# Cached keys and values of one group per slab in 16 KB pieces, and where the end copies are issued

## The chip, the cores and the metric

One Trainium2 chip, all eight cores, one launch. The time is that of the slowest core in microseconds of device time. All data are float32.

## The reference

One inference step of one decoder layer, for a prompt of 256 tokens and for 8 sequences that each append 4 tokens to a cache of 2048. What matters here:

```
h = x @ w_in                                   # q, k, v of mixer A, of three groups of mixer B, two gates
A: window 128, 16 query heads on 2 kv heads, sink logit
B: three groups (window 128, step 1), (512, 4), (2048, 16), 8 heads each, combined by their softmax sums
mix = (sig(g_a) * (oa @ w_oa) + sig(g_b) * (ob @ w_ob)) @ w_out
x1 = LN(ALPHA*x + mix);  y = LN(ALPHA*x1 + (silu(x1 @ w_gate) * (x1 @ w_up)) @ w_ffn_out)
# a new token t of a sample reads cached rows n*step + t of a group, n = 0..127, keys and values
# returned too: every cache moved on by 4 rows (kv_all[:, 4:])
```

The shift by four rows touches whole caches: 508 rows of 1024 floats for group 2, 2044 for group 3, per sequence.

## The kernel before

Core c computes the prompt's tokens c, c+8, ... and the c-th sample sequence, 36 tokens in all; every core reads all weights, in some 256 MB of loads.

**The stream.** SyncE loads 125 chunks in order through a ring of six slots `raw[0..5]`, 128 partitions by 16 KB each. `STREAM` lists the first 42: 34 chunks of the input projection (`w_pairs`, `w_gates`, `w_kvqa`), then `G_GATE + 2` and `G_GATE + 3` with the two cache chunks between them; then 6 merge chunks, 8 of `w_out` (from chunk 48), 44 of the first FFN matrix (from 56) and the second one's, the last five smaller. For chunk c SyncE waits until `chunk_used` is c - 5 (the chunk six places back is used), TensorE waits for `raw_in`. TensorE has the attention's small steps between the chunks' matmuls (`between`): the sample logits after half of the third chunk of `G_GATE + 2`, the sample's values after half of the third chunk of `G_GATE + 3`.

**The cache rows.** Groups 2 and 3 need, of every 4 or 16 cache rows, the first four: 127 x 4 rows that are at the same time a part of the shifted cache to be returned. They are therefore loaded once and stored again from SBUF. Chunk 34 (`C_KEYS`) holds the keys of both groups, chunk 40 (`C_VALUES`) the values of both: `load_kept(c, kv)`, pieces of 2048 bytes at a stride of 4096 in DRAM, split by `SPREAD` into partitions 0 to 111 and 112 to 126. `turned_keys` transposes the keys on TensorE, VectorE copies them to `KT23`; `cached_values` reads the values out of the ring slot. `store_kept` on GpSimd stores each chunk once it has landed; the slot is loaded again only when SyncE has seen `kept_out` at 64 or 128.

**The copies.** What is left of the shift goes DRAM to DRAM in 18 `PIECES`: all of cache a and c1, and 16 pieces of group 3 with 16 runs of 24,576 bytes each (384 KB). GpSimd issues ten of them when `chunk_used` reaches the values of `SHIFT_AT`, and the last eight when chunk `CHUNKS - 3` has landed; it then waits for all copies and stores. Its other work stands in the order of its program: small copies of queries (QBD, QAS), the stores of new keys and values (kvb, kva), the LNR load.

**The end.** The last matmuls of the second FFN matrix, then a LayerNorm on VectorE (with a square root on ScalarE), and SyncE stores Y in two halves and waits for them.

Of the kernel before, what the change touches and what calls it, by code (L numbers as in the profile page):

```python
# [24 lines left out]
P = 128  # L25
# [3 lines left out]
DB, DS = 8, 4  # L29
# [18 lines left out]
W = 512  # L48
# [14 lines left out]
G_V1Q1, G_Q2K1, G_V3K3, G_V2K2, G_Q3QA, G_KVQA, G_GATE = range(7)  # L63
G_CK, G_CV = 10, 11
PAIRS = [("k", C_VB, "q", C_QB), ("q", C_QB + W, "k", C_KB), ("k", C_VB + 2 * W, "k", C_KB + 2 * W),
# [9 lines left out]
    + [(g, k) for g in ORDER[4:8] for k in range(4)] \  # L75
    + [(G_GATE + 2, k) for k in range(2)] + [(G_CK, 0)] + [(G_GATE + 2, k) for k in range(2, 4)] \
    + [(G_GATE + 3, k) for k in range(3)] + [(G_CV, 0), (G_GATE + 3, 3)]
USED = {g: STREAM.index((g, 3)) + 1 for g in ORDER}
C_KEYS, C_VALUES = STREAM.index((G_CK, 0)), STREAM.index((G_CV, 0))
USED_CK, USED_CV = C_KEYS + 1, C_VALUES + 1  # L80
COPIED = {g: n + 1 for n, g in enumerate(ORDER)}
# [12 lines left out]


S_NEW = P
S_B2 = S_NEW + BG * DS
# [8 lines left out]
SPREAD = ((0, 112), (112, NG))  # L106
KEPT_IN = {C_KEYS: 4, C_VALUES: 6}

# [3 lines left out]
PIECES = [("ca", 16, 1984, 0, 1984), ("c1", 16, 7936, 0, 7936)] + C3_RUNS  # L112
SHIFT_AT = (16, 18, 20, 22, 25, 28, 42, 44, 46, 48)

# [62 lines left out]
def build(nc, a, o):  # L177
# [3 lines left out]
    with ExitStack() as ctx:  # L181
# [44 lines left out]
        KVAN = place("KVAN", [P, 2, WA])  # L226
        X2N = place("X2N", [P, W])
        TT = place("TT", [P, 8, W])
        SA = place("SA", [P, 4, SEQ])
# [56 lines left out]
        tz_out, kv_out, copy_out, y_out = sem("tz_out"), sem("kv_out"), sem("copy_out"), sem("y_out")  # L286
        kept_out = sem("kept_out")

# [19 lines left out]
        def landed(c):  # L308

            return 16 * sum(KEPT_IN.get(n, 1) for n in range(c % RING, c + 1, RING))  # L310

        def kept_rows(flat, g, kv, p):

            n, rows = (DS * NG, DS) if g == 0 else (16 * NG, 16)
            base = 0 if g == 0 else 12 * 1024
            return flat[base:base + n * 1024].rearrange("(n t v e) -> n t v e", t=rows, v=2, e=W)[p, 0:DS, kv]

        def kept(c):

            return raw[c % RING][:, :].rearrange("p (g t e) -> p g t e", g=2, t=DS)  # L320

# [23 lines left out]
        def _(sp):  # L345
# [7 lines left out]

            def load_kept(c, kv):

                for g, name in enumerate(("c2", "c3")):
                    for first, last in SPREAD:
                        p = slice(first, last)
                        sp.dma_start(kept(c)[p, g], kept_rows(a[name], g, kv, p)).then_inc(raw_in[c % RING], 16)
                    if kv:  # L360
                        sp.dma_start(kept(c)[NG:P, g], a["cv23"][g, 0:1]).then_inc(raw_in[c % RING], 16)

            xa = a["xa"].rearrange("(m k) (q s) t e -> m (k q) (s t) e", k=2, s=2)
            for c in range(CHUNKS):
# [7 lines left out]
                if c in (C_KEYS, C_VALUES):  # L372
                    load_kept(c, int(c == C_VALUES))
                    continue
                dst = raw[c % RING][:, :]
                pair = dst.rearrange("p (k e) -> p k e", k=2)
# [20 lines left out]
                sp.dma_start(dst, src).then_inc(raw_in[c % RING], 16)  # L397
            for b in range(2):
                sp.wait_ge(y_done, b + 1)
                sp.dma_start(o["y"][b], Y[0:M + T, b, :]).then_inc(y_out, 16)  # L400
            sp.wait_ge(y_out, 32)


        @block.gpsimd
        def _(pool):
# [17 lines left out]

            def shift_piece(name, runs, step, first, n):

                src, dst = (bass.AP(t.tensor, t.offset + first, [[step, runs], [1, n]]) for t in (a[name], o["new_" + name]))
                pool.dma_start(dst, src).then_inc(copy_out, 16)  # L427

            def shift(first, last):

                for n, c in enumerate(SHIFT_AT):
                    if first <= c < last:
                        pool.wait_ge(chunk_used, c)
                        shift_piece(*PIECES[n])

            def store_kept(c, kv):

                pool.wait_ge(raw_in[c % RING], landed(c))
                for g, name in enumerate(("c2", "c3")):
                    for first, last in SPREAD:  # L440
                        p = slice(first, last)
                        pool.dma_start(kept_rows(o["new_" + name], g, kv, p), kept(c)[p, g]).then_inc(kept_out, 16)

# [27 lines left out]

            shift(shifted, USED[G_KVQA])
            pool.wait_ge(own_copied, COPIED[G_KVQA])
# [325 lines left out]
        def _(pe):  # L799
# [9 lines left out]
            def chunk(c):  # L809
                pe.wait_ge(raw_in[c % RING], landed(c))  # L810
                return raw[c % RING]

# [109 lines left out]

            def turned_keys(keys):

                for n in range(2 * DS):
                    job(8 + n, [(slice(P * pair, P * pair + NG), keys[0:NG, n // DS, n % DS, P * pair:P * pair + P], slice(0, NG))
                                for pair in range(4)])

# [74 lines left out]
            for c, (g, k) in enumerate(STREAM):  # L1003
                if g in (G_CK, G_CV):
                    chunk(c)
                    if g == G_CK:
                        turned_keys(kept(c))
                        continue
                    for n in range(2):
                        ins = cached_values(n, kept(c))  # L1010
                    ins.then_inc(chunk_used, 1)
                    continue
# [11 lines left out]
                for j in range(4):  # L1024
# [264 lines left out]
```

## Time and profile before

| | |
|---|---|
| time, median of 3 runs | 851.62 us (849.53 to 860.03) |
| profiled execution: time | 848.97 us |
| span of its slowest core (core 5) | 847.1 us (the others 835.8 to 844.9) |
| TensorE busy | 79% of the span |
| VectorE, ScalarE, GpSimd busy | 7%, 5%, 5% |
| bytes moved by core 5's DMA engines | 270.68 MB, mean 320 GB/s |
| granted TensorE clock, core 5 | 0.917 of full speed |

The span runs from the first to the last instruction of a core; the time is some 2 us longer. Busy shares are means over stages with different limits. A window's DMA share is the mean busy share of the core's 16 DMA engines, and can read a little over 1.

### The profile page before, as it was taken

What the parts mean: (1) busy time and instruction counts of PE and PEld (TensorE: products, weight loads), DVE (VectorE), ACT (ScalarE), POOL (GpSimd) and SP (SyncE); (2) the same over time, 40 slices, a digit from 0 to 9 for tenths busy, and PEclk for the clock granted to TensorE, in tenths of its full rate; (3) what the DMA queues carried; (4) which work ended last, traced back from release to release, by engine and by line L of the source; (5) the groups of instructions that cost most, each with busy time, mean ns of one, the idle gap of its engine ahead of it and who ended that gap; (6) DMA issues with size and microseconds to landing.
All of it is one profiled execution on the core that took longest, in us unless ns stands there. A gap on an engine that the chain in (4) does not pass through costs nothing.

```text
span 847.1 us, 6186 instructions; the slowest of 8 cores (835.8 to 847.1 us)
## 1 busy us (share of the span) xinstructions
PE 669.5 (79%) x2772; PEld 244.0 (29%) x2772; DVE 58.9 (7%) x167; ACT 39.9 (5%) x78; POOL 40.1 (5%) x87
## 2 busy tenths in 40 slices
PE   3999999697899999988879777757668677577680
PEld 0233333232344557333222222212222223222220
DVE  0010001010014210010020000000000000000001
ACT  0002000000002100000101000000000000000000
POOL 2006000000003010000000000000000000000010
PEclk9999999999899986999989998999998999988995
DMA  8999999999999799999999999999999999999986
GB/s 264 334 320 301 325 333 335 285 320 312 339 244 324 272 273 334 296 310 326 342 347 343 346 333 342 345 347 341 344 343 342 347 337 344 341 347 342 340 275 149
DMA packets 30566, 270.68 MB, mean 320 GB/s; under 512 B 7593, under 2 KB 9796, under 8 KB 14008
## 3 DMA queue, kind: packets, MB, share of 16 engines
q1 hardware_dynamic: 22972, 256.29, 91.3%
q0 software_dynamic: 3440, 13.98, 5.7%
q10 hardware_dynamic: 4128, 0.02, 0.3%
q8 instruction: 22, 0.36, 0.2%
q14 instruction: 4, 0.03, 0.0%
HBM read 265.11 MB, written 12.09 MB: 327 GB/s over the span
## 4 chain that ended last, share of the span: by engine, by line
DMA 55%; PE 41%; DVE 2%; issue 0%; SPq 0%
PE bank L801 40%; DMA raw<-in_w_f 38%; DMA raw<-in_w_pairs 10%; DMA raw<-in_w_out 8%; PE bank L804 1%; DVE U L778 0%; DVE X L785 0%; DVE STATS L767 0%; DVE KT L694 0%; DVE Y L785 0%; DVE SA L678 0%; SPq L367 0%; DVE MV L769 0%; DVE VAR L774 0%; DVE KT L693 0%
## 5 line engine op out<-in xcount | busy, mean ns | idle before, releaser
L801 PE MATMUL bank<-raw,X1T 128*64 128x512 f32 x704 | 182.2, 666 | 68.5 <-DMA raw<-in_w_f 68.4
L801 PE MATMUL bank<-raw,XA 128*64 128x512 f32 (+3 forms) x480 | 167.8, 578 | 22.5 <-DMA raw<-in_w_pairs 22.5
L801 PE MATMUL bank<-raw,XQ 128*64 128x512 f32 x416 | 135.7, 665 | 8.5 <-DMA raw<-in_w_pairs 8.5
L801 PE MATMUL bank<-raw,HT 128*64 128x512 f32 x352 | 91.4, 666 | 38.4 <-DMA raw<-in_w_f 38.4
L801 PEld LDWEIGHTS bank<-raw,X1T 128*64 128x64 f32 x704 | 51.7, 151 | 190.8 <-DMA raw<-in_w_f 96.6
L801 PEld LDWEIGHTS bank<-raw,XA 128*64 128x64 f32 (+1 forms) x480 | 56.6, 160 | 123.7 <-issue 97.4
L801 PEld LDWEIGHTS bank<-raw,HT 128*64 128x64 f32 x352 | 31.0, 151 | 97.7 <-issue 96.7
L801 PEld LDWEIGHTS bank<-raw,XQ 128*64 128x64 f32 x416 | 33.4, 149 | 71.7 <-issue 59.9
L801 PE MATMUL bank<-raw,MIXT 128*64 128x512 f32 x128 | 33.0, 656 | 11.7 <-DMA raw<-in_w_out 10.5
L427 POOL DMA_DIRECT2D out_new_c<-in_c x17 | 8.3, 491 | 534.7 <-DMA raw<-in_w_f_tail 449.1
L801 PE MATMUL bank<-raw,OAT 128*64 128x512 f32 x64 | 28.3, 595 | 0.0
L794 DVE TENSOR_TENSOR HP<-bank,SG 128x256 f32<-128x256 f32 x11 | 4.7, 424 | 261.2 <-ACT SG L564 261.2
L801 PEld LDWEIGHTS bank<-raw,MIXT 128*64 128x64 f32 x128 | 10.4, 149 | 33.1 <-issue 31.1
L801 PE MATMUL bank<-raw,OBT 128*64 128x512 f32 x32 | 14.6, 598 | 0.0
L558 ACT ACTIVATE Z<-bank 128x512 f32<-128x512 f32 x11 | 6.6, 597 | 169.0 <-PE bank L801 169.0
L767 DVE BATCH_NORM_STATS2 STATS<-bank 128x6 f32<-128x512 f32 x4 | 2.7, 694 | 169.1 <-PE bank L801 169.1
L801 PEld LDWEIGHTS bank<-raw,OAT 128*64 128x64 f32 x64 | 8.5, 137 | 16.5 <-issue 16.3
L801 PEld LDWEIGHTS bank<-PTS,raw 128*128 128x128 f32 x64 | 11.0, 273 | 1.3 <-issue 1.3
L801 PE MATMUL bank<-PTS,raw 128*128 128x8 f32 x64 | 11.1, 317 | 0.0
L801 PE MATMUL bank<-LNR,HALF 2*128 2x512 f32 x16 | 9.0, 640 | 0.0
L804 PEld LDWEIGHTS bank<-ident,Z 128*128 128x128 f32 x44 | 6.1, 207 | 9.2 <-issue 9.2
L539 ACT ACTIVATE LNG<-bank 128x512 f32<-128x512 f32 x8 | 4.8, 597 | 77.3 <-PE bank L801 77.3
(198 smaller groups left out, 236.3 us busy)
## 6 DMA issues: line engine op xcount, KB each, us to landing
raw<-in_w_f SPq DMA_DIRECT2D x64, 2048.0 KB, 32.9
raw<-in_w_pairs SPq DMA_DIRECT2D x20, 2048.0 KB, 31.0
raw<-in_w_gates SPq DMA_DIRECT2D x16, 2048.0 KB, 28.2
raw<-in_w_out SPq DMA_DIRECT2D x8, 2048.0 KB, 32.6
raw<-in_w_merge SPq DMA_DIRECT2D x6, 2048.0 KB, 25.0
out_new_c<-in_c POOLq DMA_DIRECT2D x16, 384.0 KB, 9.1
raw<-in_w_kvqa SPq DMA_DIRECT2D x4, 1536.0 KB, 30.9
raw<-in_c SPq DMA_DIRECT2D x4, 896.0 KB
```

The lines of the kernel that those rows point to most:

```text
L427: pool.dma_start(dst, src).then_inc(copy_out, 16)
L539: nc.scalar.activation(LNG[:, n // 2, n % 2, :], bank[6 + n % 2][:, :], ACT.Copy).then_inc(gain_copied, 1)
L558: nc.scalar.activation(Z[:, i % 2, :], bank[i % 2][:, :], ACT.Copy).then_inc(z_copied, 1)
L767: ins = nc.vector.bn_stats(STATS[:, b, :], bank[4 + b][:, :])
L794: link(nc.vector.tensor_tensor(HP[:, i % 2], gu[:, :, 0:M], SG[:, i % 2], ALU.mult))
L801: return nc.tensor.matmul(out, lhsT, rhs, start=start, stop=stop, **kw)
L804: return nc.tensor.transpose(out, in_, ident[q, q])
```

## The change

- The two cache chunks are now one group each with keys and values together, `G_KEPT` 0 (group 2) and 1 (group 3), and stand next to each other as chunks 34 and 35. A partition's four rows are contiguous in DRAM, so a piece is 16,384 bytes, in the load and in the store.
- The slot table `SLOT` and the list `FREED` say which chunk's slot a new chunk takes: 40 takes that of 36, 41 and 42 those of 34 and 35. Before 41 and 42 SyncE waits for the group's stores (`kept_out[g]`) and for `values_moved`.
- GpSimd copies both groups' values to `V23`, over the dead `TT`, once `rows_ready` says that the sample logits are done; `cached_values` is part of `sample_values` and reads `V23`. VectorE waits for `values_pe` in the place of `chunk_used`.
- GpSimd stores group 2 before the QAS copies and group 3 after them, ahead of the kvb stores.
- `SHIFT_AT` has 14 entries, the last four pieces are issued by ScalarE, and SyncE at its end waits for all copies. GpSimd waits for none of them.

```
-G_CK, G_CV = 10, 11
+G_KEPT = 10
...
-    + [(G_GATE + 2, k) for k in range(2)] + [(G_CK, 0)] + [(G_GATE + 2, k) for k in range(2, 4)] \
-    + [(G_GATE + 3, k) for k in range(3)] + [(G_CV, 0), (G_GATE + 3, 3)]
+    + [(G_GATE + 2, k) for k in range(2)] + [(G_KEPT, 0), (G_KEPT, 1)] + [(G_GATE + 2, k) for k in range(2, 4)] \
+    + [(G_GATE + 3, k) for k in range(4)]
...
+FREED = list(range(CHUNKS - RING))
+for n in range(2):
+    FREED.insert(C_KEPT + 2, FREED.pop(C_KEPT))
+SLOT = list(range(RING))
+for c in FREED:
+    SLOT.append(SLOT[c])
...
-SHIFT_AT = (16, 18, 20, 22, 25, 28, 42, 44, 46, 48)
+SHIFT_AT = (16, 18, 20, 22, 24, 26, 28, 30, 35, 37, 42, 44, 46, 48)
...
+        V23 = at("V23", [P, 2, DS, W], turned_at)
...
-            return flat[base:base + n * 1024].rearrange("(n t v e) -> n t v e", t=rows, v=2, e=W)[p, 0:DS, kv]
+            return flat[base:base + n * 1024].rearrange("(n t v e) -> n t v e", t=rows, v=2, e=W)[p, 0:DS]
...
+            def load_kept(c, g, name):
+
+                for first, last in SPREAD:
+                    p = slice(first, last)
+                    sp.dma_start(kept(c)[p], kept_rows(a[name], g, p)).then_inc(raw_in[SLOT[c]], 16)
+                sp.dma_start(kept(c)[NG:P, :, 1], a["cv23"][g, 0:1]).then_inc(raw_in[SLOT[c]], 16)
...
                 if c >= RING:
-                    sp.wait_ge(chunk_used, c - RING + 1)
-                if c - RING in (C_KEYS, C_VALUES):
-                    sp.wait_ge(kept_out, 64 if c - RING == C_KEYS else 128)
+                    last = FREED[c - RING]
+                    sp.wait_ge(chunk_used, last + 1)
+                    if last in (C_KEPT, C_KEPT + 1):
+                        sp.wait_ge(kept_out[last - C_KEPT], 32)
+                        sp.wait_ge(values_moved, last - C_KEPT + 1)
...
+            sp.wait_ge(copy_out, 16 * len(SHIFT_AT))
+            sp.wait_ge(late_copy_out, 16 * (len(PIECES) - len(SHIFT_AT)))
             sp.wait_ge(y_out, 32)
...
+            shift(shifted, USED[G_KVQA])
+            store_kept(0, "c2")
             pool.wait_ge(turn_copied, 7)
...
-            shift(shifted, USED[G_KVQA])
+            store_kept(1, "c3")
             pool.wait_ge(own_copied, COPIED[G_KVQA])
...
-            store_kept(C_KEYS, 0)
-            shift(USED[G_KVQA], USED_CV)
-            store_kept(C_VALUES, 1)
-            pool.wait_ge(chunk_used, USED_CV)
+            pool.wait_ge(rows_ready, 1)
+            for n in range(2):
+                nc.gpsimd.tensor_copy(V23[:, n], kept(C_KEPT + n)[:, :, 1]).then_inc(values_moved, 1)
+            shift(USED[G_KVQA], USED_VALUES)
+            pool.wait_ge(chunk_used, USED_VALUES)
             pool.wait_ge(kv_out, 16 * 7)
             pool.dma_start(LNR[:, :, :, :], a["lnr"]).then_inc(late_in, 16)
-            shift(USED_CV, C_F1)
-
-            pool.wait_ge(raw_in[(CHUNKS - 3) % RING], landed(CHUNKS - 3))
-            for piece in PIECES[len(SHIFT_AT):]:
-                shift_piece(*piece)
-            pool.wait_ge(copy_out, 16 * len(PIECES))
-            pool.wait_ge(kept_out, 128)
+            shift(USED_VALUES, C_F1)
...
+            act.wait_ge(raw_in[SLOT[CHUNKS - 3]], landed(CHUNKS - 3))
+            for piece in PIECES[len(SHIFT_AT):]:
+                act.dma_start(*run_pair(*piece)).then_inc(late_copy_out, 16)
             root(1)
...
-            dve.wait_ge(chunk_used, USED_CV)
+            dve.wait_ge(values_pe, 1)
...
-            def cached_values(n, values):
-
-                for pair in range(4):
-                    for t in range(DS):
-                        rows = 32 * (DS * n + t + 1) + 8 * pair
-                        ins = mm(bank[2][:, 8 * pair:8 * pair + 8], values[:, n, t, P * pair:P * pair + P],
-                                 PTS[:, rows:rows + 8], False, n == 1 and t == DS - 1, **free)
-                return ins
+                pe.wait_ge(values_moved, 2)
+                for n in range(2):
+                    for pair in range(4):
+                        for t in range(DS):
+                            rows = 32 * (DS * n + t + 1) + 8 * pair
+                            ins = mm(bank[2][:, 8 * pair:8 * pair + 8], V23[:, n, t, P * pair:P * pair + P],
+                                     PTS[:, rows:rows + 8], False, n == 1 and t == DS - 1, **free)
+                ins.then_inc(values_pe, 1)
...
-                    if c == C_KEYS + 1 and j == 0:
+                    if c == C_KEPT + 2 and j < 2:
                         ins.then_inc(chunk_used, 1)
```

## Rows read from the trace of the kernel before

**Rows 1.** The page's slices of core 5, GB/s in each of 40 slices of 21.2 us

```profile
GB/s 264 334 320 301 325 333 335 285 320 312 339 244 324 272 273 334 296 310 326 342 347 343 346 333 342 345 347 341 344 343 342 347 337 344 341 347 342 340 275 149
```

**Rows 2.** Waits of SyncE's queue: total us, times, longest us

```profile
SPq L397 <- PE bank L801: 683.4, 113, 13.1
SPq L371 <- DMA out_new_c<-raw: 39.1, 2, 28.3
```

**Rows 3.** Windows of core 5: us, each engine's busy us, clock, DMA share, GB/s

```profile
240.00:245.00 5.00, 5.00 (x21) 1.95 (x20) 0.00 (x0) 0.00 (x0) 0.00 (x0) 1.00 0.99 199
...
240.00:265.00 25.00, 25.00 (x137) 11.14 (x137) 3.86 (x13) 3.51 (x7) 1.47 (x6) 1.00 1.04 278
...
290.00:300.00 10.00, 10.00 (x93) 7.57 (x91) 1.29 (x2) 2.37 (x6) 0.00 (x0) 0.95 0.28 99
...
300.00:320.00 20.00, 20.00 (x109) 10.87 (x108) 2.82 (x10) 0.00 (x0) 2.51 (x4) 0.84 1.03 315
...
340.00:375.00 35.00, 33.89 (x134) 13.33 (x132) 3.76 (x7) 0.60 (x1) 2.00 (x4) 1.00 1.00 299
...
700.00:800.00 100.00, 68.70 (x291) 24.66 (x289) 0.85 (x2) 1.87 (x3) 0.00 (x0) 0.91 1.00 343
824.00:842.00 18.00, 2.29 (x12) 0.84 (x8) 4.34 (x10) 0.29 (x1) 1.65 (x4) 0.58 0.87 196
```

**Rows 4.** Timeline of SyncE's queue from 190 us: start, us, what, count

```profile
229.46 7.79 SPq L359 DMA_DIRECT2D raw<-in_c  x4
238.17 30.06 SPq L397 DMA_DIRECT2D raw<-in_w_gates  x5
296.62 1.89 SPq L359 DMA_DIRECT2D raw<-in_c  x2
...
300.84 40.38 SPq L397 DMA_DIRECT2D raw<-in_w_merge  x6
```

**Rows 5.** Timeline of all engines from 800 us to the end

```profile
821.83 3.83 POOL L427 DMA_DIRECT2D out_new_c<-in_c  x8 [449.09 <-DMA raw<-in_w_f_tail]
...
827.96 0.29 ACT L546 ACTIVATE SD<-VAR,EPSC 128x1 f32<-128x1 f32 x1 [125.76 <-DVE VAR L774]
...
829.60 1.75 SPq L400 DMA_DIRECT2D out_y<-Y  x2
830.27 0.75 DVE L785 SCALAR_TENSOR_TENSOR Y<-U,RSTD,LNG 128x512 f32<-128x512 f32 x1
```

**Rows 6.** The block's end: min/median/max ns, start; core 5 twice, then core 0

```profile
L181 POOLq DRAIN  x1: 5705/5705/5705, 841.1 to 841.1; - x1
...
L181 SPq DRAIN  x1: 7/7/7, 842.3 to 842.3; - x1
...
L181 POOLq DRAIN  x1: 5705/5705/5705, 837.8 to 837.8; - x1
```

**Rows 7.** Timeline of TensorE from 280 us

```profile
285.81 3.65 PE L801 MATMUL bank<-raw,XQ 128*64 128x512 f32 x16
...
340.64 0.59 PE L801 MATMUL bank<-raw,OAT 128*64 128x512 f32 x1
...
373.07 2.37 PE L801 MATMUL bank<-raw,MIXT 128*64 128x512 f32 x10 [1.11 <-DVE MIXT L744]
```

**Rows 8.** The page's DMA issues: count, KB each, median us to landing

```profile
raw<-in_w_gates SPq DMA_DIRECT2D x16, 2048.0 KB, 28.2
...
out_new_c<-raw POOLq DMA_DIRECT2D x4, 896.0 KB, 20.7
```

**Rows 9.** GpSimd's groups by form: busy us, mean ns of one, idle before

```profile
L412 POOL MEMSET OAT<- 128x512 f32 x1 | 0.5, 547 | 0.0
...
L411 POOL MEMSET QAS<- 128x64 f32 x1 | 0.2, 173 | 0.0
```

**Rows 10.** DMA queues from 820 us to the end: packets, MB, share

```profile
q0 software_dynamic: 256, 3.15, 54.2%
```

**Rows 11.** Issues from ScalarE's queue: count, KB each, median us to landing

```profile
KN<-in_ck ACTq DMA_DIRECT2D x2, 8.0 KB, 136.0
```

More of the change, by code:

```diff
@@ L75 @@
     + [(g, k) for g in ORDER[4:8] for k in range(4)] \
-    + [(G_GATE + 2, k) for k in range(2)] + [(G_CK, 0)] + [(G_GATE + 2, k) for k in range(2, 4)] \
-    + [(G_GATE + 3, k) for k in range(3)] + [(G_CV, 0), (G_GATE + 3, 3)]
+    + [(G_GATE + 2, k) for k in range(2)] + [(G_KEPT, 0), (G_KEPT, 1)] + [(G_GATE + 2, k) for k in range(2, 4)] \
+    + [(G_GATE + 3, k) for k in range(4)]
 USED = {g: STREAM.index((g, 3)) + 1 for g in ORDER}
-C_KEYS, C_VALUES = STREAM.index((G_CK, 0)), STREAM.index((G_CV, 0))
-USED_CK, USED_CV = C_KEYS + 1, C_VALUES + 1
+C_KEPT = STREAM.index((G_KEPT, 0))
+USED_VALUES = STREAM.index((G_GATE + 3, 2)) + 1
 COPIED = {g: n + 1 for n, g in enumerate(ORDER)}
@@ L106 @@
 SPREAD = ((0, 112), (112, NG))
-KEPT_IN = {C_KEYS: 4, C_VALUES: 6}
+KEPT_IN = {C_KEPT: 3, C_KEPT + 1: 3}
 RUN = 6 * 1024
@@ L227, in build @@
         X2N = place("X2N", [P, W])
+        turned_at = cursor[0]
         TT = place("TT", [P, 8, W])
@@ L286, in build @@
         tz_out, kv_out, copy_out, y_out = sem("tz_out"), sem("kv_out"), sem("copy_out"), sem("y_out")
-        kept_out = sem("kept_out")
+        kept_out = [sem("kept_out2"), sem("kept_out3")]
+        late_copy_out = sem("late_copy_out")
+        values_moved, values_pe = sem("values_moved"), sem("values_pe")
         chunk_used = sem("chunk_used")
@@ L308, in landed, with run_pair, kept_rows @@
         def landed(c):
-            return 16 * sum(KEPT_IN.get(n, 1) for n in range(c % RING, c + 1, RING))
-        def kept_rows(flat, g, kv, p):
+            return 16 * sum(KEPT_IN.get(n, 1) for n in range(c + 1) if SLOT[n] == SLOT[c])
+        def run_pair(name, runs, step, first, n):
+            return [bass.AP(t.tensor, t.offset + first, [[step, runs], [1, n]]) for t in (o["new_" + name], a[name])]
+        def kept_rows(flat, g, p):
             n, rows = (DS * NG, DS) if g == 0 else (16 * NG, 16)
             base = 0 if g == 0 else 12 * 1024
-            return flat[base:base + n * 1024].rearrange("(n t v e) -> n t v e", t=rows, v=2, e=W)[p, 0:DS, kv]
+            return flat[base:base + n * 1024].rearrange("(n t v e) -> n t v e", t=rows, v=2, e=W)[p, 0:DS]
         def kept(c):
-            return raw[c % RING][:, :].rearrange("p (g t e) -> p g t e", g=2, t=DS)
+            return raw[SLOT[c]][:, :].rearrange("p (t v e) -> p t v e", t=DS, v=2)
         def halves(job):
@@ L352, in pair_rows @@
                 return w.rearrange("(m k) p e -> m p k e", k=2)[n]
[L354 to L361, printed above, removed]
+            def load_kept(c, g, name):
[3 more added lines that the diff above has]
+                sp.dma_start(kept(c)[NG:P, :, 1], a["cv23"][g, 0:1]).then_inc(raw_in[SLOT[c]], 16)
             xa = a["xa"].rearrange("(m k) (q s) t e -> m (k q) (s t) e", k=2, s=2)
@@ L368, in _ @@
                 if c >= RING:
-                    sp.wait_ge(chunk_used, c - RING + 1)
-                if c - RING in (C_KEYS, C_VALUES):
-                    sp.wait_ge(kept_out, 64 if c - RING == C_KEYS else 128)
-                if c in (C_KEYS, C_VALUES):
-                    load_kept(c, int(c == C_VALUES))
+                    last = FREED[c - RING]
[3 more added lines that the diff above has]
+                        sp.wait_ge(values_moved, last - C_KEPT + 1)
+                if c in (C_KEPT, C_KEPT + 1):
+                    load_kept(c, c - C_KEPT, ("c2", "c3")[c - C_KEPT])
                     continue
-                dst = raw[c % RING][:, :]
+                dst = raw[SLOT[c]][:, :]
                 pair = dst.rearrange("p (k e) -> p k e", k=2)
@@ L396, in _ @@
                     dst = dst[:, 0:D // 2 * sets].rearrange("p (s e) -> p s e", s=sets)
-                sp.dma_start(dst, src).then_inc(raw_in[c % RING], 16)
+                sp.dma_start(dst, src).then_inc(raw_in[SLOT[c]], 16)
             for b in range(2):
@@ L422, in bias @@
                 pool.dma_start(dst, bass.AP(tz_dram.tensor, head * TZ_ALL + first, rows)).then_inc(bias_in, 16)
-            def shift_piece(name, runs, step, first, n):
-                src, dst = (bass.AP(t.tensor, t.offset + first, [[step, runs], [1, n]]) for t in (a[name], o["new_" + name]))
-                pool.dma_start(dst, src).then_inc(copy_out, 16)
             def shift(first, last):
@@ L433, in shift, with store_kept @@
                         pool.wait_ge(chunk_used, c)
[L434 to L442, printed above, removed]
+                        pool.dma_start(*run_pair(*PIECES[n])).then_inc(copy_out, 16)
+            def store_kept(g, name):
+                c = C_KEPT + g
+                pool.wait_ge(raw_in[SLOT[c]], landed(c))
+                for first, last in SPREAD:
+                    p = slice(first, last)
+                    pool.dma_start(kept_rows(o["new_" + name], g, p), kept(c)[p]).then_inc(kept_out[g], 16)
             for j in range(4):
@@ L809, in chunk @@
             def chunk(c):
-                pe.wait_ge(raw_in[c % RING], landed(c))
-                return raw[c % RING]
+                pe.wait_ge(raw_in[SLOT[c]], landed(c))
+                return raw[SLOT[c]]
             def bias_table():
@@ L921, in sample_logits, with turned_keys @@
                 ins.then_inc(rows_ready, 1)
[L923 to L927, printed above, removed]
+            def turned_keys(g, rows):
+                for t in range(DS):
+                    job(8 + DS * g + t, [(slice(P * pair, P * pair + NG), rows[0:NG, t, 0, P * pair:P * pair + P], slice(0, NG))
+                                         for pair in range(4)])
             def turned_b():
@@ L985, in sample_values @@
                     mm(out, NAT[new, G_KVQA, P + 64 * kv:P + 64 * kv + 64], PTN[new, 96 + 32 * kv:96 + 32 * kv + 32], False, True)
-            def cached_values(n, values):
-                for pair in range(4):
-                    for t in range(DS):
-                        rows = 32 * (DS * n + t + 1) + 8 * pair
-                        ins = mm(bank[2][:, 8 * pair:8 * pair + 8], values[:, n, t, P * pair:P * pair + P],
-                                 PTS[:, rows:rows + 8], False, n == 1 and t == DS - 1, **free)
-                return ins
+                pe.wait_ge(values_moved, 2)
+                for n in range(2):
+                    for pair in range(4):
+                        for t in range(DS):
+                            rows = 32 * (DS * n + t + 1) + 8 * pair
+                            ins = mm(bank[2][:, 8 * pair:8 * pair + 8], V23[:, n, t, P * pair:P * pair + P],
+                                     PTS[:, rows:rows + 8], False, n == 1 and t == DS - 1, **free)
+                ins.then_inc(values_pe, 1)
             between = {(G_V1Q1, 2): bias_table, (G_V3K3, 2): turns_k1, (G_V3K3, 5): turns_q2k1, (G_V2K2, 2): turns_k3q1,
@@ L1003, in _ @@
             for c, (g, k) in enumerate(STREAM):
-                if g in (G_CK, G_CV):
+                if g == G_KEPT:
                     chunk(c)
[L1006 to L1011, printed above, removed]
+                    turned_keys(k, kept(c))
                     continue
```

## The prediction

> **What bounds the kernel now.** I read the page's slices first: the DMA engines move 340 GB/s and more through most of the second half, and visibly less at four places before it [rows 1]. The waits of SyncE's queue say the same from the other side: nearly all of its time it waits for TensorE to give back a ring slot [rows 2], which is no sign of a TensorE bound, since five or six loads are in flight meanwhile. The length is therefore (bytes to move) over (rate), plus the stretches in which the engines have nothing to do, plus what follows the last load. So I took the windows of core 5, the slowest, and looked for stretches below the plain weight stream, which is 343 GB/s at a busy share of 1.00 [rows 3]. Three stand out.
> First, the keys' load: 240 to 265 us runs at 278 GB/s although the engines are fully busy, and its worst part, 240 to 245, at 199 [rows 3]. The values' load shows the same, weaker, from 300 to 320 (315 GB/s at a share of 1.03) [rows 3].
> Second, a hole: from 290 to 300 us the share is 0.28 and the rate 99 GB/s [rows 3]. SyncE's timeline explains it: the fifth gate load was issued at 268.2 us, the next load only at 296.6 [rows 4], because the values' slot was the keys' and SyncE waited up to 28.3 us for the stores of the keys [rows 2]. What was in flight ended near 290.
> Third, the end. The last half of Y is ready and its store issued at 831.0 us [rows 5], but SyncE's wait for Y's two stores lasts until 842.3, and GpSimd's own end until 846.8 [rows 6].
> What does not bound: the merge's first chunk is issued at 300.8 us and used from 340.6 [rows 4, 7], 40 us against the 28.2 that a gate load takes to land [rows 8], so there TensorE is late and not the load, and at 373 it waits 1.11 us for VectorE and not for a load [rows 7]; only from there do loads come last again. A microsecond saved in the stream before 372 is therefore passed on to the end once TensorE has caught up: it takes 3.65 us for one chunk (16 matmul records) at full clock [rows 7], while 2.1 MB at 343 GB/s take 6.1.
>
> **The change part by part** (time of the profiled execution: 848.97 us, 1.9 above its span of 847.1 and 2.65 below the median of the three runs; I make the sum against 848.97 and do not add the 2.65, as the three spread by more).
> *Descriptors of 16 KB.* Both ways move the same 4.2 MB in and 4.2 MB out. Keys: 240 to 265 us moved 25 x 278 = 6.95 MB, which take 20.3 us at 343 GB/s: 4.7 us lost. Values: 300 to 320 us moved 20 x 315 = 6.3 MB, 18.4 us at 343: 1.6 lost [rows 3]. Together 6.3 us, and the new pieces are as long as those of the weights, so I take all of it. From 4.7 (keys alone) to 8 us. For the stores I take nothing: no window in which only they differ stands apart.
> Here a rule speaks against the gain. The row says 199 GB/s at a share of 0.99 with pieces of 2 KB [rows 3]. The Trainium skill (DMA: Bandwidth & Descriptors, in its opening table) gives 512 bytes as the smallest transfer at line rate; by it pieces of 2 KB would be at full rate and this term zero. That result is the second case below.
> *The hole.* The slots of the keys and the values are now apart, the load that follows in order reuses the slot of chunk 36, and the kept slots are freed after it. Chunk 36 is used at about 287.7 us (the 16 records from 285.8 are the second half of the chunk that the logits split and the first half of the next) [rows 7], before the engines ran dry at 290; and they have more in flight by then: the second group's store (6.2 us at 343 GB/s) and one or two more end copies, less the 4.7 us that the keys no longer lose. The next two loads need the stores and the values' move. By the landing time of gate loads, 28.2 us, the two groups, issued where the keys and the gate load behind them are issued now, at 229.5 and 238 [rows 4], are in by 258 and 266, and such stores take 20.7 us to land [rows 8]: 287. The move is two copies of 2048 elements per partition, released by the sample logits at 285.8 us. The trace has no such copy; GpSimd's memsets take 173 ns for 64 and 547 ns for 512 elements, 0.83 ns an element, so 1.8 us at least [rows 9]; a copy reads as well as writes, and I take 2 to 4 us for each. So the slots are free by 290 to 294, and chunk 40 is then still loading. The hole of 10 - 0.99 MB / 343 GB/s = 7.1 us goes; 5 to 7.1. What is late next is TensorE's own use of chunks, which holds the engines back only when all six slots hold landed chunks; when the merge begins, the last of its six loads is only being issued (341.2 us) [rows 4].
> Queued behind GpSimd's new wait for the logits are only two end copies, the wait for the kvb stores and the gain rows' load, due at 390. The stores of the first group now go ahead of the QAS copies, but issuing one is under a microsecond of GpSimd. The cached values' matmuls come ahead of the last half of gate chunk 40, on the same engine: the same work, nothing gained. They wait for the move, over by 294, and come some 25 us later.
> *Four more end copies in the middle* (384 KB each). From 340 to 375 us four of them ran: 35 x 299 = 10.5 MB less 1.6 MB of copies is 8.9 MB of weights, worth 25.9 us: 9.1 us for four, 2.3 each [rows 3]. By the queues' own rows it is less at the least: eight took 54.2% of 27.1 us, 14.7 us, 1.84 each [rows 10]; counting only their bytes at 343 GB/s, 1.15. Four: 4.6 to 10 us; I take 9.1, since the stream is what pays.
> Stream: -6.3 - 7.1 + 9.1 = -4.3 us (between -10 and +2).
> *Y behind four copies instead of eight.* The eight are issued from 821.8 us and move until 842 (824 to 842 us: 196 GB/s) [rows 3, 5]; 18 us less 1.2 for Y's 0.4 MB is 2.1 each. Four end near 833, and Y's second store, issued at 831.0, lands at about 834.5 instead of 842.3: -7.8 us (5 to 8.5). The start is the same semaphore, and ScalarE, idle for 125.8 us until 828 [rows 5], is as free to issue as GpSimd; four issues hide in that idle time, and its later table load lies ahead of the variance it waits for.
> *GpSimd's drain.* After its last wait GpSimd drains for 5.7 us, on every core the same 5,705 ns, and ends 4.5 us after SyncE's [rows 6]; the span closes with it at 847.1. Now GpSimd issues its last copy after chunk 48, near 372 us, and waits for nothing, so this drain is over by 380 and the span closes with SyncE: 847.1 - 842.4 = -4.7 us (0 if something else holds the end).
> **Sum:** 848.97 - 4.3 - 7.8 - 4.7 = 832.2; I say 832.0.
>
> **The rivals.**
> *The middle gives nothing* (0.20). The 2 KB pieces were not what slowed the two stretches (neighbouring cores, other traffic), only the hole closes, so 838.5 (848.97 - 7.1 + 9.1 - 7.8 - 4.7). For it: copies cost 2.3 us each and most of them now lie in the stream. Against: the slow rate stands where the two loads are, and nowhere else without copies.
> *The end does not shrink as said* (0.13): the drain, or a wait of its length, stays: 836.7. For it: no row shows a GpSimd drain that starts early. Against: it starts with GpSimd's own last wait on each core, not with SyncE's end [rows 6].
> *The middle gives more* (0.15): copies cost what their bytes cost, 4.6 instead of 9.1 us: 827.6.
> *Slower* (0.05): ScalarE's queue puts the late copies on few engines. All its traffic so far is two loads of 8 KB that took 136 us to land [rows 11], and the trace has no DRAM to DRAM copy on it. Four pieces are 64 runs; at 1.84 us for each run on its engine, k engines take 118 / k us. Down to 5 engines it is no loss against before; from 4 it is, and with 2 it ends at 824 - 4.3 + 59 + 1.9 = 880. Against: SyncE's loads of 16 KB pieces are spread evenly.
> *The values' move comes late* (0.02): GpSimd is held to beyond 303, and each microsecond more opens the hole again.
>
> **How the numbers follow.** The forecast has 0.45. Range 825 to 841: it leaves out the slow case, and the tails of the others. Within 2% of 851.62 (what a measurement of this kernel can tell from no change) means above 834.6. Three quarters of the forecast's chance lie below that (0.34), with 0.15 of the larger gain and 0.03 of the first two rivals: 0.52 faster, 0.43 the same, 0.05 slower.
>
> **What would show it.** Windows from 230 to 320 us without a stretch under 280 GB/s; SyncE's longest wait for a store gone and loads issued at about 288, 290 and 293; last weights used 4 us earlier; Y's stores landing in 4 us rather than 11; GpSimd's drain long before the end, and the span closing within 0.3 us of SyncE's last wait. I am wrong if the new stretch runs dry while slots wait for stores, if the copies in the middle eat more than the pieces give, or if the late copies outlast Y.

## The result: 0.35% slower, with the end 13 us shorter and the stream 15 us longer

The changed kernel takes 854.78 us (median of 12 runs) against 851.61 of the kernel before: ratio 1.0035, 95% interval 1.0019 to 1.0051. I had said 832.0, with a range of 825 to 841. All ratios here, those of the experiments too, leave out executions in which one die ran disturbed; the medians do not, so the ratios are what to compare. The ratio of an experiment is to the kernel before, measured again beside it (medians of 848.6 to 849.6 us there); where an experiment is set against the changed kernel, the difference is that of the two ratios.

The page of the changed kernel is that of core 0 (span 854.5 us). Its slices answer to [rows 1]; the dips at 250 to 300 us are deeper and a new one stands at 340 to 380:

```profile
GB/s 250 329 318 312 319 334 329 303 306 307 328 252 229 357 233 307 219 267 308 327 341 347 335 352 344 341 345 330 337 349 341 341 343 344 341 341 333 344 360 230
```

For a fair comparison with the rows of before I stay on core 5 (span 849.0 after, 847.1 before). First come four windows of the kernel before, with their borders where the two kernels part. The columns are those of [rows 3]: first the window, its length and TensorE's busy time, and at the end the granted clock, the DMA share and GB/s.

```profile
240.00:270.00 30.00, 29.96 (x168) 13.89 (x167) 6.43 (x24) 3.51 (x7) 6.47 (x15) 1.00 1.03 278
270.00:300.00 30.00, 27.99 (x212) 16.05 (x212) 10.78 (x31) 6.30 (x20) 0.91 (x2) 0.93 0.75 254
300.00:340.00 40.00, 40.00 (x195) 24.33 (x196) 3.35 (x13) 0.00 (x0) 3.05 (x5) 0.71 1.01 322
340.00:370.00 30.00, 30.00 (x120) 12.00 (x117) 2.74 (x5) 0.60 (x1) 1.51 (x3) 1.00 1.00 294
```

The same windows of the changed kernel, with the plain weight stream as the last row:

```profile
240.00:270.00 30.00, 30.00 (x162) 13.35 (x163) 5.40 (x19) 3.50 (x7) 2.31 (x7) 1.00 1.01 229
270.00:300.00 30.00, 16.83 (x104) 9.91 (x108) 8.55 (x26) 2.17 (x9) 4.59 (x9) 0.68 1.00 324
300.00:340.00 40.00, 40.00 (x238) 22.57 (x231) 7.95 (x19) 4.11 (x11) 4.69 (x4) 0.80 0.95 293
340.00:370.00 30.00, 30.00 (x122) 18.57 (x124) 1.23 (x4) 0.60 (x1) 1.01 (x2) 0.68 0.77 259
700.00:800.00 100.00, 71.72 (x300) 25.58 (x302) 0.85 (x2) 0.98 (x2) 0.00 (x0) 0.91 1.00 343
```

Read three things. The kept groups' loads, now in 16 KB pieces, still move slowly with all DMA engines busy (229 GB/s at 1.01), and there are two of them in a row. TensorE, idle 2.0 us between 270 and 300 before, is idle 13.2 us now. And the DMA engines, which had their hole at 290, have it at 340 to 370 (share 0.77). TensorE's timeline says what it waited for:

```profile
270.93 1.09 PE L818 MATMUL bank<-ident,raw 127*128 127x127 f32 x8
...
278.30 3.92 PE L818 MATMUL bank<-ident,raw 127*128 127x127 f32 x16 [3.44 <-DMA raw<-in_cv]
290.34 3.68 PE L815 MATMUL bank<-raw,XQ 128*64 128x512 f32 x8 [8.12 <-DMA raw<-in_w_gates]
```

It waits 3.4 us for group 3's slab and then 8.1 us for chunk 36, the first gate chunk behind the slabs. After that idling its eight records take 3.68 us, where sixteen take 3.65 at full clock [rows 7]: it starts again at the lower of its two levels, 1.2 GHz (the mean granted clock from 270 to 300 us is 0.68 of full speed, against 0.93 before). GpSimd's and SyncE's timelines show the order in which things went out:

```profile
237.44 0.49 POOL L448 DMA_DIRECT2D out_new_c<-in_c  x1
240.50 0.49 POOL L448 DMA_DIRECT2D out_new_c<-in_c  x1 [2.57 <-PE bank L815]
266.99 1.05 POOL L456 DMA_DIRECT2D out_new_c<-raw  x2 [26.01 <-DMA raw<-in_cv]
...
278.54 1.05 POOL L456 DMA_DIRECT2D out_new_c<-raw  x2 [9.51 <-DMA raw<-in_cv]
...
303.44 3.72 POOL L496 COPY V<-raw 128x2048 f32<-128x2048 f32 x2 [20.31 <-PE bank L815]
```

```profile
248.51 58.13 SPq L414 DMA_DIRECT2D raw<-in_w_gates  x6
307.25 54.60 SPq L414 DMA_DIRECT2D raw<-in_w_merge  x6
364.91 36.15 SPq L414 DMA_DIRECT2D raw<-in_w_out  x8
```

Both slabs land 9 to 13 us later than I had put them (267 and 278.5 us). The merge loads go out until 361.9 us instead of 341.2, the first of `w_out` at 364.9 us. The end, with rows that answer to [rows 5, 6]:

```profile
836.72 2.48 ACTq L585 DMA_DIRECT2D out_new_c<-in_c  x4
...
844.30 1.75 SPq L417 DMA_DIRECT2D out_y<-Y  x2
844.97 0.75 DVE L799 SCALAR_TENSOR_TENSOR Y<-U,RSTD,LNG 128x512 f32<-128x512 f32 x1
```

```profile
L190 POOLq DRAIN  x1: 10877/10877/10877, 392.9 to 392.9; - x1
...
L190 SPq DRAIN  x1: 7/7/7, 848.7 to 848.7; - x1
```

The last Y is ready at 845.7 us, 14.7 later than before, but the span closes 3.3 us behind it instead of 16.1. So on core 5 the end gained 12.8 us and the stream lost 14.7.

### The profile page after: what moved, and what is told of

Read it like the earlier page. It is cut to its first block, busy times and chain, and to the rows that moved or that the text cites. A ratio compares the mean times of both kernels' runs of the same rounds, so it can differ in the third digit from the quotient of the medians.

```text
span 854.5 us, 6180 instructions; the slowest of 8 cores (839.0 to 854.5 us)
## 1 busy us (share of the span) xinstructions
PE 682.0 (80%) x2772; PEld 250.9 (29%) x2772; DVE 60.3 (7%) x167; ACT 39.9 (5%) x78; POOL 38.9 (5%) x81
## 4 chain that ended last, share of the span: by engine, by line
DMA 59%; PE 40%; DVE 1%; issue 0%; SPq 0%
PE bank L815 40%; DMA raw<-in_w_f 38%; DMA raw<-in_w_gates 5%; DMA raw<-in_w_pairs 5%; DMA raw<-in_w_kvqa 4%; DMA raw<-in_w_out 3%; DMA raw<-in_w_f_tail 3%; PE bank L818 0%; DVE Y L799 0%; DVE U L792 0%; DVE STATS L781 0%; SPq L382 0%; DVE VAR L788 0%; DVE MV L783 0%; DVE RSTD L797 0%
## 5 line engine op out<-in xcount | busy, mean ns | idle before, releaser
L815 PE MATMUL bank<-raw,X1T 128*64 128x512 f32 x704 | 186.4, 678 | 69.5 <-DMA raw<-in_w_f 69.5
L815 PE MATMUL bank<-PTS,V 128*128 128x8 f32 x64 | 13.8, 361 | 0.0
L818 PE MATMUL bank<-ident,raw 127*128 127x127 f32 x32 | 5.9, 342 | 9.8 <-DMA raw<-in_cv 8.2
L815 PEld LDWEIGHTS bank<-PTS,V 128*128 128x128 f32 x64 | 13.7, 332 | 0.1
L448 POOL DMA_DIRECT2D out_new_c<-in_c x13 | 6.4, 494 | 97.0 <-PE bank L815 97.0
```

Source lines behind the costliest of these rows:

```text
L448: pool.dma_start(*run_pair(*PIECES[n])).then_inc(copy_out, 16)
L815: return nc.tensor.matmul(out, lhsT, rhs, start=start, stop=stop, **kw)
L818: return nc.tensor.transpose(out, in_, ident[q, q])
```

## The experiments

Theory A: what makes the kept rows load slowly is that the load is cut by partitions, into 0 to 111 and 112 to 126, whatever the piece. Rival B: the cached rows are slow to read, by their place or stride in DRAM. My prediction's own: the 2 KB pieces. Beside them C: the order, with its parts C1 (stores in large pieces take engine time from loads that TensorE waits for) and C2 (end copies ahead of the slabs).

### Full loads, in the changed kernel

```
-        m[name] = cache[DS:].reshape(-1)
+        m[name] = (np.concatenate([cache[DS:], cache[:DS]]) if name in ("c2", "c3") else cache[DS:]).reshape(-1)
...
-                for first, last in SPREAD:
-                    p = slice(first, last)
-                    sp.dma_start(kept(c)[p], kept_rows(a[name], g, p)).then_inc(raw_in[SLOT[c]], 16)
-                sp.dma_start(kept(c)[NG:P, :, 1], a["cv23"][g, 0:1]).then_inc(raw_in[SLOT[c]], 16)
...
+                src = bass.AP(a[name].tensor, a[name].offset + first, [[rows * 1024, P], [1, DS * 1024]])
+                sp.dma_start(raw[SLOT[c]][:, :], src).then_inc(raw_in[SLOT[c]], 16)
```

> The changed kernel, but each kept group is loaded by one DMA over all 128 partitions (the inputs of groups 2 and 3 carry the first four cache rows at their end, so partition 127 gets what the extra load brought); pieces of 16 KB, stores and order as in the changed kernel. Theory A, the split into 112 and 15 partitions makes these loads slow whatever the piece: the windows from 240 to 275 us go from about 200 to 330 GB/s or more, group 3 lands some 9 us earlier, TensorE's stall at 270 to 295 us shrinks by as much, and the time falls by 6 to 10 us against the changed kernel, to about 845. Theory B, the cached rows themselves (their place or their stride in DRAM) are slow to read: about 200 GB/s stays, and the time stays within 2 us of the changed kernel.

841.83 us, ratio 0.9923 (0.9888 to 0.9959), some 9.5 us below the changed kernel. Core 5:

```profile
240.00:270.00 30.00, 29.73 (x167) 13.81 (x167) 6.66 (x26) 3.51 (x7) 5.75 (x14) 1.00 0.99 320
270.00:300.00 30.00, 26.02 (x164) 12.49 (x164) 12.24 (x29) 6.29 (x20) 5.37 (x6) 0.83 1.00 312
...
340.00:370.00 30.00, 30.00 (x111) 11.15 (x111) 2.25 (x6) 0.60 (x1) 1.99 (x4) 0.90 0.85 242
```

The same cached rows, the same strides: 320 instead of 229 GB/s, and TensorE idles 4.0 us instead of 13.2. Theory A holds and B falls, though the rate stays a little under the 330 that I had expected. The stores of the same rows are still issued in two parts (112 and 15 partitions), here and in every other run; whether that costs anything was not tried.

### Full loads, in the kernel before

```
-                    for first, last in SPREAD:
-                        p = slice(first, last)
-                        sp.dma_start(kept(c)[p, g], kept_rows(a[name], g, kv, p)).then_inc(raw_in[c % RING], 16)
...
+                    src = bass.AP(a[name].tensor, a[name].offset + first, [[rows * 1024, P], [1024, DS], [1, W]])
+                    sp.dma_start(kept(c)[:, g], src).then_inc(raw_in[c % RING], 16)
```

> The kernel before, with its pieces of 2 KB and its order, but each load of keys or values of a group is one DMA over all 128 partitions. Theory A (the split is slow, not the piece): the keys' stretch from 240 to 250 us goes from 205 GB/s to above 300; the time falls by 0 to 7 us, since the hole at 290 us may eat the keys' part. My prediction's theory (pieces of 2 KB are slow): the rate stays near 205 GB/s and so does the time. Theory B (the cached rows are slow to read): the same, no change.

843.96 us, 0.9941 (0.9922 to 0.9961). The keys' load on core 5, first as it was before, then with full loads, in both cases in 2 KB pieces:

```profile
240.00:250.00 10.00, 10.00 (x69) 5.15 (x69) 0.53 (x2) 0.00 (x0) 0.00 (x0) 1.00 1.06 205
...
240.00:250.00 10.00, 10.00 (x74) 5.37 (x72) 1.24 (x5) 0.00 (x0) 0.00 (x0) 1.00 1.03 324
```

The rate rises from 205 to 324 GB/s. So the slow load goes away with the pieces left as they are.

### Small pieces, in the changed kernel

```
-                    sp.dma_start(kept(c)[p], kept_rows(a[name], g, p)).then_inc(raw_in[SLOT[c]], 16)
+                    for kv in range(2):
+                        sp.dma_start(kept(c)[p, :, kv], kept_rows(a[name], g, p)[:, :, kv]).then_inc(raw_in[SLOT[c]], 16)
```

> The changed kernel with its order, split and 16 KB stores, but the kept groups loaded in pieces of 2 KB (keys and values in two DMAs each). My prediction's step (pieces of 2 KB lose 6 us): slower than the changed kernel by 3 us or more and a rate below its 200 GB/s. Theory A (only the split counts): the same rate of 200 to 220 GB/s between 245 and 270 us and the same time within 2 us.

1.0040 (1.0011 to 1.0068), against 1.0035 with pieces of 16 KB: the piece alone is worth nothing that shows. Core 5 loads at about the same rate as the changed kernel, which has 209 and 211 GB/s in these two windows:

```profile
250.00:260.00 10.00, 10.00 (x74) 5.29 (x74) 1.23 (x5) 0.00 (x0) 0.00 (x0) 1.00 1.03 223
260.00:270.00 10.00, 10.00 (x52) 4.13 (x53) 3.61 (x12) 3.50 (x7) 1.84 (x6) 1.00 1.09 210
```

### Cuts of plain weight loads

```
+for n, cuts in ((8, (0, 112, P)), (16, (0, 64, P)), (24, (0, 96, P)), (32, (0, 32, P))):
+    PARTS.update({C_F1 + n + k: cuts for k in range(6)})
...
+                for first, last in zip(cuts, cuts[1:]):
+                    sp.dma_start(dst[first:last], src[first:last]).then_inc(raw_in[SLOT[c]], 16)
```

> The changed kernel, with four stretches of six chunks each of the first FFN matrix loaded in two DMAs each: partitions 0 to 111 and the rest (chunks 64 to 69), 0 to 63 and 64 to 127 (72 to 77), 0 to 95 and the rest (80 to 85), 0 to 31 and the rest (88 to 93); pieces of 16 KB everywhere. Theory A: the first stretch runs near 200 GB/s and takes 10 instead of 6.1 us a chunk, 23 us in all; the others show which splits are slow. Theory B: all four stretches at 340 GB/s.

One execution: 948.43 us. Each stretch of six cut chunks is slow, with two whole chunks between the stretches (core 1):

```profile
440.00:460.00 20.00, 17.59 (x72) 6.31 (x72) 3.37 (x11) 1.19 (x2) 0.00 (x0) 0.83 0.99 340
...
500.00:520.00 20.00, 11.28 (x32) 3.06 (x32) 0.00 (x0) 0.00 (x0) 0.00 (x0) 0.74 1.00 216
...
580.00:600.00 20.00, 11.72 (x40) 3.28 (x38) 0.00 (x0) 0.00 (x0) 0.00 (x0) 0.84 1.00 221
...
660.00:680.00 20.00, 11.66 (x32) 3.16 (x32) 0.00 (x0) 0.60 (x1) 0.00 (x0) 0.74 1.02 229
...
720.00:740.00 20.00, 12.19 (x36) 3.69 (x36) 0.85 (x2) 0.38 (x1) 0.00 (x0) 0.74 1.00 214
760.00:780.00 20.00, 13.33 (x52) 4.14 (x52) 0.85 (x2) 0.38 (x1) 0.00 (x0) 0.91 1.01 357
```

112 + 16, 64 + 64, 96 + 32 and 32 + 96 partitions are all alike, 214 to 229 GB/s, with pieces of 16 KB from contiguous weights and every engine busy. At 220 GB/s a chunk takes 9.5 instead of 6.1 us; 24 chunks lose some 80 of the 94 us measured against the changed kernel. The expectation had named only the first cut as slow and had left the others open.

> The changed kernel, with stretches of six chunks of the first FFN matrix loaded in several DMAs: chunks 64 to 69 in two halves by columns (all 128 partitions, pieces of 8 KB), 72 to 77 in eight parts by columns (pieces of 2 KB), 80 to 85 in four parts by partitions (32 each, 16 KB). Theory A (cutting the partitions is slow, since the engines then no longer write partitions of their own): the first stretch at 330 GB/s or more, the third near 220. The second tells what pieces of 2 KB cost by themselves: 340 GB/s if nothing, 215 if my prediction's step was right after all.

The same place in the code, with `dst[:, first:last]` for the first two stretches. One execution, 882.61 us, core 1:

```profile
500.00:520.00 20.00, 14.09 (x56) 4.00 (x58) 0.00 (x0) 0.60 (x1) 0.00 (x0) 0.90 1.00 334
...
540.00:560.00 20.00, 11.82 (x46) 3.71 (x46) 0.85 (x2) 0.98 (x2) 0.00 (x0) 0.91 0.98 309
560.00:580.00 20.00, 13.54 (x52) 4.22 (x50) 0.85 (x2) 0.98 (x2) 0.00 (x0) 0.83 1.01 336
...
600.00:620.00 20.00, 13.61 (x44) 3.90 (x40) 0.85 (x2) 0.98 (x2) 0.00 (x0) 0.79 1.01 224
```

Halves by columns, over all 128 partitions, run at 334; eight parts by columns, pieces of 2 KB, at 309 to 336; four parts by partitions at 224. So small pieces cost 2 to 10% against 343 GB/s, a cut of the partitions a third. The number of transfers is not the reason: eight parts by columns are fast, two by partitions are slow.

### Stores in small pieces

```
...
-                    pool.dma_start(kept_rows(o["new_" + name], g, p), kept(c)[p]).then_inc(kept_out[g], 16)
+                    for kv in range(2):
+                        pool.dma_start(kept_rows(o["new_" + name], g, p)[:, :, kv], kept(c)[p, :, kv]).then_inc(kept_out[g], 16)
```

> The changed kernel with its loads as they are, but the stores of the kept rows in pieces of 2 KB (keys and values apart), as before. Theory C1: stores in 16 KB pieces take half of each DMA engine while TensorE waits for chunk 36, small ones yield to the loads. Then TensorE's idle time from 270 to 300 us falls from 11 to 17 us to about 8, and the time falls by 3 to 6 us against the changed kernel (852 to 855 us). Theory A alone (all of the stall is the slow split loads): no change within 1.5 us.

0.9966 (0.9945 to 0.9987), 5.9 us below the changed kernel: C1 holds. TensorE's idle time on core 5 halves, to 6.6 us, though the kept rows still load slowly (199 GB/s from 240 to 270 us); in exchange SyncE waits for the stores, for which it did not wait at all with the large ones:

```profile
270.00:300.00 30.00, 23.38 (x128) 11.25 (x130) 11.52 (x25) 3.59 (x14) 10.91 (x15) 0.77 0.99 323
```

```profile
SPq L388 <- DMA out_new_c<-raw: 28.2, 2, 19.5
```

The DMA queue that carries the loads shows what they gain while stores and loads are in flight together, from 267 to 290 us on core 5 (packets, MB, share of the 16 engines), first in the changed kernel, then with small stores:

```profile
q1 hardware_dynamic: 287, 4.02, 66.9%
...
q1 hardware_dynamic: 409, 5.73, 81.4%
```

The stores, in turn, take 38.2 us to land (median) instead of 19.8.

The same edit on top of full loads and later copies (below):

> The changed kernel with loads over all 128 partitions, the four copies moved to 39 and 40, and the stores in pieces of 2 KB. If the stores' share still delays chunk 36 with fast loads, 2 to 4 us below the run with 16 KB stores (836 to 838 us). If not (TensorE idles only 2 us there by now), the same 840 within 2 us, or up to 3 us slower since small stores land later and the slots of the kept rows come free later.

0.9932 (0.9915 to 0.9949), against 0.9884 without it: 4 us slower, a little beyond the worse of the two cases I had allowed. Two windows of core 5 say where, first the one without this edit, then the one with it:

```profile
300.00:340.00 40.00, 40.00 (x207) 27.91 (x209) 3.35 (x13) 0.00 (x0) 1.98 (x4) 0.70 0.99 292
...
300.00:340.00 40.00, 40.00 (x193) 26.95 (x195) 3.36 (x13) 0.00 (x0) 2.50 (x5) 0.69 0.96 265
```

The small stores land late, SyncE waits 20.4 us for them, and the stream thins out. In these two pairs of runs they pay only where TensorE waits for loads.

### The end copies

The changed kernel with the ten middle copies of before and eight at the end (`SHIFT_AT` as before):

> The changed kernel with its slabs, but only the ten middle copies of before, and ScalarE issues eight at the end. Theory C2: the two to four copies ahead of the kept groups and chunk 36 are part of the delay, 2.3 us each: TensorE's stall shortens by 4 us, the stream ends 4 to 9 us earlier, and the four more at the end give back 6 to 8 us: the same time within 3 us as the changed kernel. If the copies in the middle cost nothing (hidden where TensorE is late): 5 to 8 us slower than the changed kernel.

1.0069 (1.0051 to 1.0088), 2.9 us above the changed kernel, TensorE's idle time unchanged (core 5 busy 16.98 us from 270 to 300, against 16.83). The time is inside what C2 allowed, but its mechanism is not there: the copies ahead of the slabs are no part of the 13 us. The next two runs are the kernel before with only its eight end copies moved to ScalarE, and then with the whole end part (in both SyncE waits for all copies and GpSimd for none):

```
+            act.wait_ge(raw_in[(CHUNKS - 3) % RING], landed(CHUNKS - 3))
+            for name, runs, step, first, n in PIECES[len(SHIFT_AT):]:
...
+                act.dma_start(dst, src).then_inc(late_copy_out, 16)
             root(1)
```

> The kernel before, with the eight end copies issued by ScalarE and waited for by SyncE, ten in the middle as before. The GpSimd drain of 5.7 us then lies off the end: 4 to 5 us faster than before (845), the stores of Y still landing some 10 us after their issue, behind eight copies. If the drain was not what held the end: no change.

> The kernel before with only the end part of the change: 14 copies in the middle, the last four issued by ScalarE, SyncE waits for all. If the two halves of the change simply add up (end -12.5 us, four more copies in the stream at 2.3 us each +9): 848 us, 3 to 4 us under the kernel before. If the copies in the middle are hidden by TensorE being late there, up to 840. If the end part is itself worth nothing, 851 or more.

0.9941 (0.9923 to 0.9959) and 0.9930 (0.9903 to 0.9957). On core 5 the last Y is ready at 828.0 and 833.2 us, the spans close at 838.8 and 836.4. The time from Y to the end is 16.1 us before, 10.8 without GpSimd at the end, 3.2 with four late copies instead of eight. SyncE's wait for Y in the first and in the second of the two:

```profile
SPq L405 <- DMA out_y<-Y: 9.9, 1, 9.9
```

```profile
SPq L405 <- DMA out_y<-Y: 2.3, 1, 2.3
```

The mean over the eight cores of the time at which Y is ready is 830.0 and 834.1 us: in these two executions four more copies in the middle cost 4.2 us. All executions together say nearer 6, with an uncertainty of some 3: the end gains 6.6 us on the mean of the cores, and the two ratios differ by only 0.9 us. Both are below the 9.1 that I had taken.

> The kernel before, in its order and with 2 KB pieces and its hole at 290 us, with full loads over 128 partitions and the end part (14 copies in the middle, four from ScalarE). By the two parts alone (0.9941 and 0.9930) the product is 0.987, 839 us. If this is as fast as the changed kernel with full loads (0.992) or faster, then slabs, values' move and the new order are worth nothing by themselves.

0.9920 (0.9893 to 0.9946): the kernel before with full loads and the end part is as fast as the changed kernel with full loads (0.9923). Slabs, the values' move and the new order are worth nothing between these two. The product of the parts, 0.987, is not reached.

The changed kernel with full loads and the copies at 28, 30, 35, 37 moved into the hole at 340 us:

```
-SHIFT_AT = (16, 18, 20, 22, 24, 26, 28, 30, 35, 37, 42, 44, 46, 48)
+SHIFT_AT = (16, 18, 20, 22, 24, 26, 39, 39, 40, 40, 42, 44, 46, 48)
```

> The changed kernel with loads over all 128 partitions, and the four copies at 28, 30, 35, 37 moved to where the DMA engines still run dry (340 to 350 us, share 0.56): two each when 39 and 40 chunks are used. If TensorE's wait for chunk 36 (3 to 5 us in the run without this) comes from the copies at 28 and 30, it goes, and the copies are free in the hole: 836 to 839 us. If TensorE is bound in that stretch by its own work and clock, no change: 841.

840.13 us, 0.9884 (0.9854 to 0.9914), the best of all. On core 5 TensorE waits for no load between 255 and 345 us, and the DMA engines are busy in every window from 240 to 370 us (shares of 0.99 to 1.01):

```profile
240.00:270.00 30.00, 30.00 (x163) 13.46 (x161) 5.40 (x19) 3.51 (x7) 4.99 (x13) 1.00 1.01 336
270.00:300.00 30.00, 27.79 (x208) 15.32 (x206) 13.51 (x35) 6.29 (x20) 5.11 (x5) 0.94 0.99 324
...
340.00:370.00 30.00, 29.14 (x118) 10.90 (x116) 2.73 (x5) 0.60 (x1) 1.98 (x4) 1.00 0.99 297
```

Its interval overlaps a little with that of the same kernel without the move (0.9923), so of the two steps only the first is beyond doubt.

## Why the prediction was wrong, step by step

*Descriptors of 16 KB, -6.3 us: wrong cause.* The slow stretches were there, and both were loads in 2 KB pieces; but they were also the only loads cut by partitions, and I took the one difference and did not weigh the other. The piece alone gives nothing (1.0040 against 1.0035), the full load gives the rate (320 and 324 GB/s). The rule of the Trainium skill that I had set against the row (DMA: Bandwidth & Descriptors, opening table "Specifications": line rate from 512 bytes) comes close for pieces of 2 KB, which ran at 309 to 336 GB/s against 343. The same page, in "Rules for kernel authors", advises against two transfers to disjoint partition halves, because both use the same 16 engines and serialize; here they do not merely serialize, they lose a third of the rate (64 + 64 partitions, 221 GB/s). Its section "The descriptor swizzle" says that in a load of 128 partitions each engine writes one port of SBUF. That a cut breaks this would explain the loss, but no run here shows the ports: why a cut is slow stays open.

*"So there TensorE is late and not the load": the step that failed most.* I had shown it for chunk 42 and used it for the whole stretch. For chunk 36 I never worked out when it lands. In the new order it stands behind two slow slabs (3 to 4 us each over a normal chunk) and beside two stores whose 16 KB pieces take their share of every engine. That the load comes last there is shown by TensorE's own rows; that the slow loads make most of it, by the full loads (idle time 13.2 to 4.0 us, 9.5 us of time); that the stores have a part, by the small ones (to 6.6 us, 5.9 us of time). The two fixes do not add.

*The hole, -7.1 us: closed and reopened.* From 290 to 300 us the share is indeed near 1. But the next load after 270 us went out at 305.8 and not at 288, since SyncE waited 35.5 us for TensorE to use chunk 36, and the engines ran dry later, at 350. The rows are SyncE's waits for TensorE (total us, times, longest us) and one window of core 5:

```profile
SPq L414 <- PE bank L815: 743.1, 114, 35.5
```

```profile
350.00:360.00 10.00, 10.00 (x35) 5.09 (x37) 0.54 (x3) 0.00 (x0) 0.51 (x1) 0.54 0.35 123
```

Two things made this. TensorE, late by its stall and at the lower clock after it, gave slots back late: its first merge matmul starts at 361.3 us instead of 340.6. And the new order has a pause of its own. Chunk 40, a gate chunk, is given back only after the sample's cached values (13.8 us of TensorE), which now stand between its halves; before, they stood behind the third chunk of this gate and held only their own slot. The load that takes the slot of chunk 40 therefore goes out 24.6 us after the one before it, where the longest such pause among the merge loads was 11.3 us before:

```profile
332.26 29.58 SPq L414 DMA_DIRECT2D raw<-in_w_merge  x3
...
356.82 5.03 SPq L414 DMA_DIRECT2D raw<-in_w_merge  x2
```

With full loads, where TensorE idles only 4.0 us, the pause is the same (24.7 us, 319.3 to 344.0), and the engines still run at a share of 0.56 from 340 to 350 us. So a part of the hole was moved and not closed. "The same work, nothing gained" in the prediction counted TensorE's time for these matmuls and not the slot that waits behind them. No run gives chunk 40 back earlier, so the price of this alone is not known. I had named six landed chunks as the next limit and then called it out of reach, because I moved the loads in time and left TensorE where it was.

*Four more copies, +9.1 us: mis-sized.* 4.2 us by the profiles of the two runs that differ in nothing else, nearer 6 by their times. In [rows 3] I had charged to four copies all that the stretch from 340 to 375 lost, though GpSimd issued the last of them only at 372.3 us; the lower part of my range (4.6 to 10) fits better.

*The end, -7.8 and -4.7 us: right.* 7.6 and 5.3 on core 5 by the two steps, 12.8 in the changed kernel. GpSimd drains at 392.9 us, for 10.9 us there, and nobody waits. Eight copies from ScalarE's queue hold Y as long as eight from GpSimd's did (SyncE's wait 9.9 against 10.8 us), so the rival of the slow queue is out; so is the one that the drain stays.

*The values' move* took 1.9 us for each group, just under the 2 to 4 that I had taken.

Of the rivals, "the middle gives nothing" had the right doubt (the pieces are not what slows these loads), but not the cut by partitions as the reason, and its price of 838.5 was too low, since it kept TensorE's timeline fixed too. The sum by its terms on core 5: forecast -4.3 for the stream and -12.5 for the end, measured +14.7 and -12.8. The 19 us between the stream terms are not fully divided up: 9.5 come back with full loads, 3 more with the copies moved; the rest lies in the new order, chunk 40's slot among it, and in clocks that differ from run to run, and stays open.

## What to carry to other kernels

Load all 128 partitions in one transfer: pad or rearrange the input so that the last partition is there, and cut by columns if a transfer must be cut. When a change puts bytes ahead of a load, work out when that load lands and when its user needs it, for the first chunk behind the change and not for one further on. When work is moved between the parts of a chunk, ask which slot now waits for it. When two things differ between a slow transfer and a fast one, test both before changing one.

## What the runs showed of the hardware that I had not expected

- A load of 2 MB in 16 KB pieces runs at 343 GB/s over 128 partitions at once, and at 214 to 229 when it is issued as two or four loads over parts of the partitions, at a DMA busy share of 1.00 to 1.02 either way. Cuts at 32, 64, 96 and 112 partitions are alike.
- Stores issued by GpSimd in 16 KB pieces take more from loads in flight than the same bytes in 2 KB pieces: the loads' queue moved 4.02 instead of 5.73 MB in 23 us, and the kernel took 5.9 us more where TensorE waited for the loads, while SyncE waited 28.2 us less for the stores.
- The drain at GpSimd's end took 5.7 us on every core when it came at the end of the program, and 10.9 us (core 5) when it came in the middle.
